# A fused two-layer model kernel on one Trainium2 core: the experts' groups in turns, two experts at a time

## The chip, the core and the metric

The program runs on one core of one Trainium2 chip. The metric is the device time of one execution in microseconds. The core has TensorE (PE, with its weight loads in a row of their own, PEld), VectorE (DVE), ScalarE (ACT), GpSimd (POOL), and SyncE (SP), which here issues nearly all DMAs. Sixteen DMA engines share each transfer.

## The reference

Two layers over 256 tokens of width 1024, all in fp32. Each layer has a mixer of four branches (a sparse attention, an RWKV-7 scan, an mLSTM and a forgetting attention), gated and merged. The first layer then has a dense feed-forward, the second a mixture of eight experts, of which each token takes two. The change touches the mixture alone:

```
logits = t @ router
top_v, top_i = top_k(logits, 2);  top_p = softmax(top_v)
gate = sum(one_hot(top_i, 8) * top_p)
for e in range(8):
    y = y + gate[:, e:e+1] * ((silu(t @ w1[e]) * (t @ w3[e])) @ w2[e])
```

The matrices w1 and w3 of an expert are 1024x3584, w2 is 3584x1024: 42 MiB for one expert, 336 MiB for the eight, read once from HBM.

## The kernel before, in words

**The weights' stream.** All weights lie in HBM as one stream of pieces of 1 MiB (128 partitions x 2048 fp32). An expert has 42 of them: seven groups of 512 hidden columns with 4 pieces each (w1 and w3 together), and then 14 pieces of w2. SyncE loads them two at a time (2 MiB, `load_pair`) into a ring of nine pair slots (`RING_EXPERT` = 18 pieces). `PAIR_SLOTS` is the order in which the slots are first filled: five of them as soon as the second layer's mixer is merged, three as the ring of the layer before is left, and the ninth after the router's logits, as it lies where the router's input was. From then on each load waits until both pieces that were in its slot are used (semaphore `piece_used`, counted by TensorE).

**The places.** Tokens are routed (`route`), the experts are sorted by how many tokens they have, and each sits at one of eight places: even places are wide (`HOLD` = 96 tokens), odd ones narrow (64 tokens). The expert that sits first is always expert 0, so its weights can be loaded before the routing is known; for the others SyncE waits for `placed` and reads the expert's number. If a place holds too few tokens, a second section (`over_`) runs; here it doesn't.

**One expert** (`expert`, L1308): `gather` picks its tokens by a matmul with a 0/1 matrix and VectorE scales them into `hsel`. Then seven times `up` (L1263): for 8 chunks of the width, `side_by_side` (L1250) multiplies the tokens by the weights. In a wide place the tokens are three blocks of 32 columns, each against 256 weight columns in four column strips of the array (12 matmuls); in a narrow place one block of 64 against 512 in two strips (2 matmuls). A fp32 matmul is two instructions in the trace. ScalarE takes the silu, VectorE the product, `turn` (L1279) transposes it one group later, and ScalarE copies it to `actT`. After the seventh `up` TensorE gathers the next expert's tokens, and `down` (L1288) does the 28 blocks of w2. The result (`yexp`) is copied out, split into a high and a low fp32r part (ScalarE, then VectorE), and `scatter` (L1229) returns it to the tokens with three fp32r products for each half of the width and each half of the tokens; `add` puts it on the residual. The scatters of an expert stand behind the first and second `up` of the next one; those of the last expert stand alone at the end, before the last norm and the store.

The queues run in program order: each of TensorE, ScalarE, VectorE and SyncE goes through the experts in the order above, and the semaphores tie them together. While routing and gathering wait, `keep_busy` (L686 to L690) gives TensorE fp32 matmuls whose results nobody reads.

Of the kernel before, what the change touches and what calls it, by code (L numbers as in the profile page):

```python
# [22 lines left out]
P = 128  # L23
# [126 lines left out]
RING, RING_EXPERT, RING_OVER = 5, 18, 14  # L150
# [7 lines left out]
PAIR_SLOTS = list(range(PAIRS_LOW + 1, PAIRS)) + sorted(range(PAIRS_LOW), key=lambda i: LEFT_AT[i]) + [PAIRS_LOW]  # L158
# [16 lines left out]
OVERS = len(OVER_PLACE)  # L175

# [90 lines left out]
def build(nc, x_in, stream, small_in, row_in, const_in, final_in, out):  # L267
# [59 lines left out]
    placed[0] = placed_ring + PAIRS_LOW * 2 * PIECE  # L327
    hsel = place("hsel", [P, KC, HOLD], F32)
    actT = place("actT", [P, EXP_BLOCKS, HOLD], F32)

    pickT_h, pickT_l = const_r[:, 640:896], const_r[:, 896:1152]
    assert placed[0] <= arena_at and placed[0] + 2 * PIECE > arena_at
# [136 lines left out]
    pick = area(TT, HOLD)  # L469
    pickg = area(TT, P)  # L470

    yexp_l = arena_r[:, top[0]:top[0] + D]
    yexp = area(D)
    yexp_h = (arena_r[:, top[0]:top[0] + 512], const_r[:, 128:640])
    area(512)
# [11 lines left out]
    key, ranked = over[:, 0:8], rtmp[:, 0, 0:8]  # L487
    final_g = small[:, 0:D]
# [40 lines left out]
    def _(sp):  # L529
# [24 lines left out]
        def load_pair(p, j, n, before, e=None):  # L554

            if before is not None:
                sp.wait_ge(sem("piece_used"), before + 2 if e is None else e * EXP_PIECES + (before + 2))
            src = stream[n:n + 2] if p is None else stream[bass.ds(p * EXP_PIECES + (FIRST_EXPERT + j), 2)]
            sp.dma_start(pair(n), src.rearrange("a p n -> (a p n)").rearrange("(p n) -> p n", p=P)).then_inc(piece_in(n), 16)
# [3 lines left out]
        for j in range(0, EXP_PIECES, 2):  # L563
            n = FIRST_EXPERT + j
            left = LEFT_AT[pair_slot(n)]
            if j < RING_EXPERT and pair_slot(n) > PAIRS_LOW:
                load_pair(None, j, n, None)
            elif j < RING_EXPERT and pair_slot(n) == PAIRS_LOW:
                sp.wait_ge(sem("router_logits"), 1)
                load_pair(None, j, n, None)  # L570
            elif j < RING_EXPERT and left < FIRST_EXPERT - 1:
                load_pair(None, j, n, left - 1)
            else:
                if not drained_out:
                    drained(sp, 1, "out1b")
                    drained_out = True
                load_pair(None, j, n, n - RING_EXPERT if j >= RING_EXPERT else None)
        sp.wait_ge(sem("placed"), 1)
        for i in range(1, EXPERTS):
            expert = sp.value_load(place_i[0:1, i:i + 1], min_val=0, max_val=EXPERTS - 1)  # L580
            for j in range(0, EXP_PIECES, 2):
                n = FIRST_EXPERT + i * EXP_PIECES + j
                load_pair(expert, j, n, n - RING_EXPERT)
# [3 lines left out]
        with sp.If(more > 0):  # L587
            sp.wait_ge(sem("main_down"), EXPERTS)
# [12 lines left out]
    def _(pe):  # L601
# [84 lines left out]
        def keep_busy(b, n):  # L686


            for _ in range(n):
                mm(pb[b][:, 0:256], c_("before"), c_("masks"), start=True, stop=True)  # L690
# [523 lines left out]
        def gather(tag, wide):  # L1214

            width = HOLD if wide else P // 2
            for b in range(2):
                for j in range(4):
                    k = 4 * b + j
                    for tt in range(TT):  # L1220
                        ins = mm(pb[2 + b][:, j * width:j * width + width], xn[:, tt, k * P:k * P + P], pick[:, tt, 0:width],  # L1221
                                 start=tt == 0, stop=tt == 1)
                ins.then_inc(sem(tag + "gathered"), 1)
            width = HOLD if wide else P
            for tt in range(TT):
                ins = nc.tensor.transpose(pb[7][0:width, tsl(tt)], pickg[:, tt, 0:width], ident)
            ins.then_inc(sem(tag + "gathered"), 1)

        def scatter(tag, s, wide, tt):  # L1229

            if wide:
                for half in range(2):
                    if tt == 1:
                        pe.wait_ge(sem(tag + "added"), s * 4 + (half + 1))
                    o, hs, cols = pb[4 + half][:, :], slice(0, HOLD), slice(half * 512, half * 512 + 512)
                    mm(o, pickT_h[hs, tsl(tt)], yexp_h[half][hs, :], start=True, stop=False)
                    mm(o, pickT_h[hs, tsl(tt)], yexp_l[hs, cols], start=False, stop=False)
                    mm(o, pickT_l[hs, tsl(tt)], yexp_h[half][hs, :], start=False, stop=True).then_inc(sem(tag + "scattered"), 1)
                return

            if tt == 1:
                pe.wait_ge(sem(tag + "added"), s * 4 + 2)
            for lhs, rhs in ((pickT_h, yexp_h[0]), (pickT_h, yexp_l), (pickT_l, yexp_h[0])):
                for half in range(2):
                    hs = slice(64 * half, 64 * half + 64)
                    ins = mm(pb[4 + half][:, :], lhs[hs, tsl(tt)], rhs[hs, 0:512], start=rhs is not yexp_l and lhs is pickT_h, stop=lhs is pickT_l)
                    if lhs is pickT_l:
                        ins.then_inc(sem(tag + "scattered"), 1)

        def side_by_side(bank0, lhsT, rhs, wide, first, last):  # L1250
# [7 lines left out]
            else:  # L1258
                for half in range(2):
                    ins = smm(pb[bank0][64 * half:64 * half + 64, :], lhsT[:, 0:64], rhs[:, 512 * half:512 * half + 512], first, last)  # L1260
            return ins

        def up(tag, first, wide, k, g, e):  # L1263

            if g >= 2:
                pe.wait_ge(sem(tag + "act"), k * EXP_GROUPS + (g - 1))
            for c in range(KC):
                n = first + 4 * g + c // 2
                if c % 4 == 0:
                    arrived(n, e)  # L1270
                ins = side_by_side(2 * (g % 2), hsel[:, c, :], raw(n).rearrange("p (k n) -> p k n", k=2)[:, c % 2, :],
# [7 lines left out]
        def turn(tag, wide, k, g):  # L1279

            pe.wait_ge(sem(tag + "act"), k * EXP_GROUPS + (g + 1))
            if g >= 1:
                pe.wait_ge(sem(tag + "actT"), k * EXP_GROUPS + g)
            for j in range(THIRDS if wide else 2):
                ins = nc.tensor.transpose(pb[6][:, j * P:j * P + P], act[:, g % 2, j * P:j * P + P], ident)  # L1285
            ins.then_inc(sem(tag + "turned"), 1)

        def down(tag, first, wide, k, e):  # L1288

            for c in range(EXP_BLOCKS // 2):  # L1290
                n = first + 4 * EXP_GROUPS + c
                if c % 2 == 0:
                    arrived(n, e)
                    pe.wait_ge(sem(tag + "actT"), k * EXP_GROUPS + (c // 2 + 1))
                for i in range(2):
                    b = 2 * c + i
                    at = b if wide else 4 * (b // 4) + 2 * (b % 2) + b % 4 // 2
                    ins = side_by_side(4, actT[:, at, :], raw(n).rearrange("p (k n) -> p k n", k=2)[:, i, :],
                                       wide, b == 0, b == EXP_BLOCKS - 1)
                if c < EXP_BLOCKS // 2 - 1:  # L1300
                    ins.then_inc(sem("piece_used"), 1)
            ins.then_inc(sem(tag + "down"), 1)
            pend[0] = 1

        def yexp_ready(tag, s):
            pe.wait_ge(sem(tag + "yexp_lo"), s + 1)

        def expert(tag, first, wide, before, after, k, s, e=None):  # L1308

            pe.wait_ge(sem(tag + "hsel"), k + 1)  # L1310
            up(tag, first, wide, k, 0, e)
            if s is not None:
                yexp_ready(tag, s)
                scatter(tag, s, before, 0)
            up(tag, first, wide, k, 1, e)
            turn(tag, wide, k, 0)
            if s is not None:
                scatter(tag, s, before, 1)
            for g in range(2, EXP_GROUPS):
                up(tag, first, wide, k, g, e)  # L1320
                turn(tag, wide, k, g - 1)
            if after is not None:
                pe.wait_ge(sem(tag + "pick"), k + 2)
                pe.wait_ge(sem(tag + "pickT"), k + 1)
                gather(tag, after)
            turn(tag, wide, k, EXP_GROUPS - 1)
            if s is not None:
                pe.wait_ge(sem(tag + "added"), s * 4 + 4)
            down(tag, first, wide, k, e)
# [3 lines left out]
        pe.wait_ge(sem("main_pick"), 1)  # L1333
        gather("main_", WIDE[0])
        keep_busy(6, 2)
        for i in range(EXPERTS):
# [1115 lines left out]
```

## Time and profile before

| | us |
|---|---|
| median of 3 runs | 1685.98 |
| lowest and highest | 1683.12 and 1688.79 |
| the profiled execution, its own time | 1682.87 |
| its span, first to last instruction | 1681.1 |
| busy in the span: PE / DVE / ACT | 1617.6 / 612.4 / 447.4 |

The span is cut into 40 slices of 42 us in the profile's page. The mixture of experts is the second half: the first expert weights are asked for at 798.8 us, and the last piece is used at about 1665 us. Matmul ends are modelled, so busy time of PE isn't PE at its peak; what TensorE costs is better read from the distance between starts in the timeline, and what the DMAs cost from the bytes moved in a stretch and from the time at which a transfer's user starts.

### The profile page before, as it was taken

To read this page: it belongs to the slowest core of one execution; us is meant where nothing else is said; L and a number is where in the kernel's file an instruction comes from. 1 tells how busy PE (TensorE), PEld (TensorE's weight loads), DVE (VectorE), ACT (ScalarE), POOL (GpSimd) and SP (SyncE) were. 2 spreads that over 40 slices of the span, in tenths; PEclk is the share of its full clock that TensorE was granted. 3 is DMA by queue.
4 is the path that set the end of the run, shared out by engine and by line. 5 is a ranking of instruction groups with operands and counts; after the bars stand their busy time and mean duration, and the time that the engine had idled before them with its cause. 6 is when DMAs were issued, how large, how long until landed. Compare 5 with 4: busy or idle time off the path is not lost.

```text
span 1681.1 us, 34749 instructions
## 1 busy us (share of the span) xinstructions
PE 1617.6 (96%) x15676; PEld 1091.0 (65%) x15676; DVE 612.4 (36%) x1036; ACT 447.4 (27%) x693; POOL 32.3 (2%) x27
## 2 busy tenths in 40 slices
PE   6999999999999999999999999999999999899995
PEld 6977767799988977777866534565345643356431
DVE  3667685645544677775510010101111010010101
ACT  3554533544533555533300000000100010000101
POOL 0000030000000000030000000000000000000000
PEclk9989999999999989999999999999999999999998
DMA  6423413345653423413989999999999999999993
GB/s 253 176 101 126 150 52 126 140 178 186 228 204 145 176 101 127 150 53 125 409 320 382 363 423 427 426 426 424 427 428 425 425 425 428 427 425 425 426 428 164
DMA packets 41108, 472.75 MB, mean 281 GB/s; under 512 B 4544, under 2 KB 4544, under 8 KB 5632
## 3 DMA queue, kind: packets, MB, share of 16 engines
q1 hardware_dynamic: 40592, 468.86, 69.2%
q8 instruction: 126, 2.06, 0.5%
q0 software_dynamic: 368, 1.65, 0.2%
q14 instruction: 22, 0.18, 0.0%
HBM read 469.44 MB, written 1.05 MB: 280 GB/s over the span
## 4 chain that ended last, share of the span: by engine, by line
PE 82%; DMA 9%; DVE 5%; ACT 2%; issue 1%; SPq 0%; DVEq 0%; ACTq 0%
PE bank L608 69%; DMA pairs_high<-stream 6%; DMA pairs_low<-stream 2%; DVE ring_a_r L1708 1%; PE bank L1221 1%; DVE arena L1708 1%; PE bank L1285 1%; PE bank L690 1%; PE bank L984 1%; DVE arena L1714 1%; PE bank L895 1%; ACT high_a L1378 1%; DMA smalls<-small 1%; PE bank L804 1%; PE bank L976 1%
## 5 line engine op out<-in xcount | busy, mean ns | idle before, releaser
L608 PE MATMUL bank<-pairs_high,hsel 128*32 128x256 f32 (+1 forms) x4320 | 334.6, 408 | 4.2 <-DMA pairs_high<-stream 4.2
L608 PEld LDWEIGHTS bank<-pairs_high,hsel 128*32 128x32 f32 (+1 forms) x4320 | 161.9, 113 | 161.2 <-issue 83.3
L1708 DVE TENSOR_TENSOR ring_a_r<-ring_a,high_a 128x2048 fp32r<-128x2048 f32 x82 | 188.0, 2296 | 125.0 <-ACT high_a L1378 124.9
L1708 DVE TENSOR_TENSOR arena<-arena,bank 128x256 f32<-128x256 f32 (+2 forms) x122 | 44.5, 392 | 465.7 <-ACT arena L1631 452.9
L1378 ACT ACTIVATE high_a<-ring_a 128x2048 fp32r<-128x2048 f32 x82 | 157.1, 1916 | 135.8 <-PE bank L608 117.0
L608 PE MATMUL bank<-pairs_high,actT 128*32 128x256 f32 (+1 forms) x2048 | 165.0, 413 | 7.3 <-DMA pairs_high<-stream 7.3
L608 PE MATMUL bank<-hT_h,ring_a_r 128*128 128x256 f32 (+1 forms) x592 | 167.4, 283 | 0.0
L608 PE MATMUL bank<-high_a,hT_h 128*128 128x512 f32 (+1 forms) x416 | 165.0, 397 | 0.8 <-issue 0.8
L608 PE MATMUL bank<-pairs_low,hsel 128*32 128x256 f32 (+1 forms) x1952 | 161.9, 415 | 0.2 <-DMA pairs_low<-stream 0.2
L608 PE MATMUL bank<-ring_a_r,hT_h 128*128 128x512 f32 (+1 forms) x416 | 159.7, 384 | 0.0
L608 PE MATMUL bank<-high_a,hT_l 128*128 128x512 f32 (+1 forms) x416 | 159.6, 384 | 0.0
L1631 ACT ACTIVATE arena<-bank 128x256 f32<-128x256 f32 (+1 forms) x84 | 26.2, 346 | 474.9 <-PE bank L608 474.9
L608 PEld LDWEIGHTS bank<-pairs_high,actT 128*32 128x32 f32 (+1 forms) x2048 | 78.1, 114 | 90.7 <-issue 40.2
L608 PEld LDWEIGHTS bank<-pairs_low,hsel 128*32 128x32 f32 (+1 forms) x1952 | 74.1, 114 | 79.3 <-issue 44.1
L608 PE MATMUL bank<-hT_h,high_a 128*128 128x256 f32 (+1 forms) x416 | 119.0, 286 | 3.4 <-DVE hT_l L1714 3.2
L608 PE MATMUL bank<-hT_l,high_a 128*128 128x256 f32 (+1 forms) x416 | 117.6, 283 | 0.0
L608 PEld LDWEIGHTS bank<-hT_h,ring_a_r 128*128 128x128 f32 (+1 forms) x592 | 113.0, 191 | 0.0
L608 PEld LDWEIGHTS bank<-high_a,hT_h 128*128 128x128 f32 x416 | 79.4, 191 | 19.6 <-issue 5.1
L608 PEld LDWEIGHTS bank<-high_a,hT_l 128*128 128x128 f32 x416 | 79.1, 190 | 16.1
L608 PEld LDWEIGHTS bank<-ring_a_r,hT_h 128*128 128x128 f32 x416 | 79.4, 191 | 15.1 <-issue 1.0
L608 PE MATMUL bank<-pairs_low,actT 128*32 128x256 f32 (+1 forms) x1088 | 81.3, 405 | 4.8 <-DMA pairs_low<-stream 4.8
L608 PEld LDWEIGHTS bank<-hT_h,high_a 128*128 128x128 f32 (+1 forms) x416 | 79.2, 190 | 5.0 <-DVE hT_l L1714 3.9
(324 smaller groups left out, 1790.3 us busy)
## 6 DMA issues: line engine op xcount, KB each, us to landing
pairs_high<-stream SPq DMA_DIRECT2D x113, 2048.0 KB, 27.5
pairs_low<-stream SPq DMA_DIRECT2D x55, 2048.0 KB, 27.4
ring_a<-stream SPq DMA_DIRECT2D x107, 1024.0 KB, 4.8
consts<-const SPq DMA_DIRECT2D x1, 1079.0 KB, 7.1
resid<-x SPq DMA_DIRECT2D x1, 1024.0 KB, 5.0
y<-xn SPq DMA_DIRECT2D x2, 512.0 KB, 2.7
smalls<-small SPq DMA_DIRECT2D x1, 824.5 KB, 10.7
smalls<-small POOLq DMA_DIRECT2D x1, 824.5 KB, 7.1
```

The source lines that it names most:

```text
L608: ins = mm(o, lhsT, rhs, start=start, stop=stop)
L690: mm(pb[b][:, 0:256], c_("before"), c_("masks"), start=True, stop=True)
L804: ins = nc.tensor.transpose(bank(ep)[:, j * P:j * P + P], src[:, tt, h, sblk * P:sblk * P + P], ident)
L895: mm(o, foxq[ps, j, tsl(tt)], foxk[ps, j, 0:ns], start=True, stop=False)
L976: ins = mm(bank(ep)[cs, (q % 4) * 64:(q % 4) * 64 + 64], levd[j % 2][cs, q, :], Xd[cs, q, :], start=True, stop=True)
L984: ins = mm(bank(ep)[cs, (q % 4) * 64:(q % 4) * 64 + 64], lhs[cs, q, :], rhs[cs, q, :], start=True, stop=True)
L1221: ins = mm(pb[2 + b][:, j * width:j * width + width], xn[:, tt, k * P:k * P + P], pick[:, tt, 0:width], start=tt == 0, stop=tt == 1)
L1285: ins = nc.tensor.transpose(pb[6][:, j * P:j * P + P], act[:, g % 2, j * P:j * P + P], ident)
L1378: a(high(n), raw(n), ACT.Copy).then_inc(sem("split_hi"), 1)
L1631: ins = a(sil[:, g % 2, to].rearrange("p (a n) -> p a n", n=P), cols, ACT.Silu)
L1708: return v.tensor_tensor(o, i0, i1, op)
L1714: return v.scalar_tensor_tensor(out=o, in0=i0, scalar=s, in1=i1, op0=op0, op1=op1, **k)
```

## The change

- The experts are no longer done one after the other. They go in four pairs of a wide and a narrow place, and the unit is a turn: one group's `up` (4 pieces) or one group's `down` (2 pieces). In a pair the wide and the narrow place take turns: wide up 0, narrow up 0, wide up 1, and so on, then the downs in the same way. `TURNS` is written out at the top, and TensorE, ScalarE, VectorE and SyncE follow it.
- In the first pair the wide place (expert 0) is four groups ahead: wide up 0 to 3, then narrow up 0, wide up 4, narrow up 1, ..., so that the last four downs of the narrow place stand alone. The first 16 pieces are expert 0's, so that they don't need the routing; `placed` is waited for at piece 16 (`AHEAD`).
- The ring has eight pair slots and not nine (`RING_EXPERT` = 16). `hsel` and `actT` now lie where the router's input was, and each has a narrow twin (`hsel_n`, `actT_n`). All five high slots are filled at once when the mixer is merged; no slot waits for the router.
- Tokens of both places are gathered together, ahead of the first pair and after the last `up` of each pair.
- The results aren't split: `scatter_pair` does one fp32 matmul for the wide place and one for the narrow place into the same bank, for each half of the width and of the tokens, once per pair. The copies to fp32r parts (`yexp_high`, the subtractions to `yexp_l`, `pickT_h`, `pickT_l`) are gone.
- `keep_busy` multiplies another constant.

```
-RING, RING_EXPERT, RING_OVER = 5, 18, 14
+RING, RING_EXPERT, RING_OVER = 5, 16, 14
-PAIR_SLOTS = list(range(PAIRS_LOW + 1, PAIRS)) + sorted(range(PAIRS_LOW), ...) + [PAIRS_LOW]
+PAIR_SLOTS = list(range(PAIRS_LOW, PAIRS)) + sorted(range(PAIRS_LOW), ...)
...
+UP, DOWN = "up", "down"
+TURNS = []
+for _p in range(EXPERTS // 2):
+    _lead = 4 if _p == 0 else 0
+    _wide = [(UP, True, g) for g in range(EXP_GROUPS)] + [(DOWN, True, g) for g in range(EXP_GROUPS)]
+    _narrow = [(UP, False, g) for g in range(EXP_GROUPS)] + [(DOWN, False, g) for g in range(EXP_GROUPS)]
+    _pair = _wide[:_lead]
+    for _w, _n in zip(_wide[_lead:] + [None] * _lead, _narrow):
+        _pair += [_t for _t in ((_n, _w) if _lead else (_w, _n)) if _t]
+    TURNS.append(_pair)
+AHEAD = 16
...
+        for p, turns in enumerate(TURNS):              # SyncE
+            ...
+            for t, (kind, wide, g) in enumerate(turns):
+                for i in range(0, 4 if kind == UP else 2, 2):
+                    ...
+                        before = n - RING_EXPERT
+                    if m == AHEAD:
+                        sp.wait_ge(sem("placed"), 1)
+                        experts[1] = sp.value_load(place_i[0:1, 1:2], ...)
+                    load_pair(experts[0 if wide else 1], ..., n, before)
...
+        def scatter_wide(half, tt, alone):
+            return mm(pb[4 + half][:, :], pickT[0:HOLD, tsl(tt)], yexp[0:HOLD, half * 512:half * 512 + 512], start=True, stop=alone)
+        def scatter_narrow(half, tt):
+            hs = slice(64 * half, 64 * half + 64)
+            return mm(pb[4 + half][:, :], pickT_n[hs, tsl(tt)], yexp_n[hs, :], start=False, stop=True)
+        def scatter_pair(p, tt):
+            for half in range(2):
+                if tt == 1:
+                    pe.wait_ge(sem("main_added"), p * 4 + half + 1)
+                scatter_wide(half, tt, False)
+                scatter_narrow(half, tt).then_inc(sem("main_scattered"), 1)
...
+        def gather_pair(p):
+            pe.wait_ge(sem("main_pick"), p + 1)
+            ...
+            gather("main_", True, 0, pick)
+            gather("main_", False, 2, pick_n)
+            turn_weights("main_", 3, 0, pickg)
+            turn_weights("main_", 3, T, pickg_n)
...
+        def experts_pair(p):
+            for t, (kind, wide, g) in enumerate(TURNS[p]):
+                if kind == UP:
+                    ...
+                    up("main_", n0, wide, 2 * (u % 2))
+                else:
+                    ...
+                    down("main_", n0, wide, g)
+                if t and TURNS[p][t - 1][0] == UP:
+                    ...
+                    turn("main_", TURNS[p][t - 1][1], before % 2)
+                if p and t < TT:
+                    if t == 0:
+                        yexp_ready(p - 1)
+                    scatter_pair(p - 1, t)
+                if t == last_up + 1 and p + 1 < len(TURNS):
+                    gather_pair(p + 1)
...
+        def choose_pair(p):                             # VectorE
+            choose(True, slice(2 * p, 2 * p + 1))
+            choose(False, slice(2 * p + 1, 2 * p + 2)).then_inc(sem("main_pick"), 1)
```

## Rows read from the trace of the kernel before

**Rows 1.** The page, slices of 42 us: share of the DMA engines, and bytes moved.
```profile
DMA  6423413345653423413989999999999999999993
GB/s 253 176 101 126 150 52 126 140 178 186 228 204 145 176 101 127 150 53 125 409 320 382 363 423 427 426 426 424 427 428 425 425 425 428 427 425 425 426 428 164
```
**Rows 2.** Windows: stretch, length, busy us (count) per engine, clock, DMA share, GB/s.
```profile
844.00:858.00 14.00, 14.00 (x240) 8.90 (x242) 1.18 (x3) 0.55 (x2) 0.00 (x0) 1.00 0.55 207
858.00:962.00 104.00, 104.00 (x1847) 63.16 (x1843) 5.94 (x19) 6.39 (x20) 0.00 (x0) 1.00 0.96 372
980.00:1646.00 666.00, 653.18 (x7658) 324.23 (x7657) 69.98 (x167) 54.54 (x150) 0.00 (x0) 1.00 1.01 426
1646.00:1660.00 14.00, 10.93 (x48) 3.18 (x48) 0.00 (x0) 0.00 (x0) 0.00 (x0) 1.00 0.48 205
```
**Rows 3.** Timeline of SyncE: start, us, issues of loads merged, count.
```profile
798.76 2.48 SPq L559 DMA_DIRECT2D pairs_high<-stream  x5
...
851.49 10.69 SPq L559 DMA_DIRECT2D pairs_high<-stream  x3
...
963.98 8.93 SPq L559 DMA_DIRECT2D pairs_high<-stream  x3
```
**Rows 4.** Every load of a pair (line L559): us from issue to landing.
```profile
DMA to landing us min/median/max: 7.7/27.4/40.2
```
**Rows 5.** Timeline of TensorE up to expert 0: start, us, instructions merged.
```profile
835.84 5.43 PE L690 MATMUL bank<-consts 128*128 128x256 f32 x24
841.22 3.81 PE L1221 MATMUL bank<-arena,xn 128*128 128x96 f32 x32
844.87 0.38 PE L1226 MATMUL bank<-consts_r,arena 128*96 128x128 f32 x2
845.08 1.03 PE L690 MATMUL bank<-consts 128*128 128x256 f32 x4
846.04 16.18 PE L608 MATMUL bank<-pairs_high,hsel 128*32 128x256 f32 x296
```
**Rows 6.** Timeline of VectorE there: the choice of the first place's tokens.
```profile
840.12 1.04 DVE L1711 TENSOR_SCALAR arena<-consts,arena 128x96 f32<-128x96 f32 x4
```
**Rows 7.** Timeline of TensorE: start of expert 1, then expert 2 (wide) up to expert 3.
```profile
962.73 2.37 PE L608 MATMUL bank<-pairs_high,hsel 128*64 128x512 f32 x10
...
1068.45 10.57 PE L608 MATMUL bank<-pairs_high,hsel 128*32 128x256 f32 x192
1078.95 0.55 PE L1285 MATMUL bank<-consts_r,arena 128*128 128x128 f32 x3
1079.43 10.57 PE L608 MATMUL bank<-pairs_high,hsel 128*32 128x256 f32 x192
...
1158.51 5.36 PE L608 MATMUL bank<-pairs_high,actT 128*32 128x256 f32 x96
1163.80 7.09 PE L608 MATMUL bank<-pairs_high,hsel 128*64 128x512 f32 x32
```
**Rows 8.** Timeline of TensorE in expert 5 (narrow), where it comes to wait for DMAs.
```profile
1390.92 7.09 PE L608 MATMUL bank<-pairs_high,hsel 128*64 128x512 f32 x32
...
1398.31 7.09 PE L608 MATMUL bank<-pairs_low,hsel 128*64 128x512 f32 x32
...
1442.92 3.65 PE L608 MATMUL bank<-pairs_low,actT 128*64 128x512 f32 x16 [1.24 <-DMA pairs_low<-stream]
1447.81 3.65 PE L608 MATMUL bank<-pairs_low,actT 128*64 128x512 f32 x16 [1.24 <-DMA pairs_low<-stream]
```
**Rows 9.** Timeline from the last arrival on, TensorE and VectorE.
```profile
1661.26 3.65 PE L608 MATMUL bank<-pairs_low,actT 128*64 128x512 f32 x16 [1.23 <-DMA pairs_low<-stream]
...
1664.96 0.69 DVE L2263 COPY arena<-bank 128x512 f32<-128x512 f32 x1 [33.34 <-PE bank L608]
...
1670.53 1.29 DVE L1708 TENSOR_TENSOR resid<-resid,bank 128x512 f32<-128x512 f32 x2 [1.16 <-PE bank L1246]
```

More of the change, by code:

```diff
@@ L487, in build @@
     key, ranked = over[:, 0:8], rtmp[:, 0, 0:8]
+    assert top[0] <= ARENA
+    assert [SMALL[w][0] for w in ("w_uq", "w_qidx", "w_uv")] == [0, 512, 768] and SMALL["w_uv"][1] == 256
     final_g = small[:, 0:D]
@@ L1212, in route, with gather @@
             mm(pb[5][:, 2 * E1:3 * E1], c_("ones")[:, 0:P], took[:, 1, :], start=False, stop=True).then_inc(sem("ranks"), 1)
-        def gather(tag, wide):
+        def gather(tag, wide, bank0, chosen):
             width = HOLD if wide else P // 2
[L1217 to L1224, printed above, removed]
-            for tt in range(TT):
-                ins = nc.tensor.transpose(pb[7][0:width, tsl(tt)], pickg[:, tt, 0:width], ident)
-            ins.then_inc(sem(tag + "gathered"), 1)
@@ L1229, in scatter @@
[L1229 to L1248, printed above, removed]
+            here = 4 if wide else KC
@@ new lines, in gather, with turn_weights @@
+            for k in range(KC):
+                at = k % here * width
+                for tt in range(TT):
+                    ins = mm(pb[bank0 + k // here][:, at:at + width], xn[:, tt, k * P:k * P + P], chosen[:, tt, :],
+                             start=tt == 0, stop=tt == 1)
+                if k % here == here - 1:
+                    ins.then_inc(sem(tag + "gathered"), 1)
+        def turn_weights(tag, bank_, at, chosen):
+            width = chosen.shape[2]
+            for tt in range(TT):
+                ins = nc.tensor.transpose(pb[bank_][0:width, at + tt * P:at + tt * P + P], chosen[:, tt, :], ident)
+            ins.then_inc(sem(tag + "turned_weights"), 1)
@@ L1305, in yexp_ready, with turn @@
[L1305 to L1329, printed above, removed]
+        def turn(tag, wide, i):
+            for j in range(THIRDS if wide else 2):
+                ins = nc.tensor.transpose(pb[6][:, j * P:j * P + P], act[:, i, j * P:j * P + P], ident)
+            ins.then_inc(sem(tag + "turned"), 1)
@@ new lines, in over_gather, with over_scatter, over_turn @@
+        def over_gather():
+            gather("over_", True, 2, pick)
+            turn_weights("over_", 7, 0, pickg)
+        def over_scatter(s, tt):
+            for half in range(2):
+                if tt == 1:
+                    pe.wait_ge(sem("over_added"), s * 4 + (half + 1))
+                scatter_wide(half, tt, True).then_inc(sem("over_scattered"), 1)
+        def over_turn(k, g):
+            pe.wait_ge(sem("over_act"), k * EXP_GROUPS + (g + 1))
+            if g >= 1:
+                pe.wait_ge(sem("over_actT"), k * EXP_GROUPS + g)
+            turn("over_", True, g % 2)
@@ L1347, in _ @@
             pe.wait_ge(sem("over_pick"), 1)
[L1348 removed]
+            over_gather()
             for half in range(2):
@@ L2287, in gate_up @@
             ins.then_inc(sem(tag + "act"), 1)
-        def expert(tag, wide, before, k, s, following):
-            hsel_in(tag, wide, k)
-            if s is not None:
-                yexp_in(tag, s, before)
-            for g in range(1, EXP_GROUPS + 1):
-                gate_up(tag, wide, k, g - 1)
-                if s is not None and g <= TT:
-                    add(tag, s, g - 1)
-                if g == TT:
-                    ve.wait_ge(sem(tag + "pickT_hi"), k + 1)
-                    rows = slice(0, HOLD if wide else P)
-                    tt_(pickT_l[rows, :], pb[7][rows, 0:T], pickT_h[rows, :].bitcast(F32), ALU.subtract).then_inc(sem(tag + "pickT"), 1)
-                if g == 4:
-                    following()
@@ L2314, in _ @@
-        yexp_in("main_", EXPERTS - 1, WIDE[-1])
+        hsel_pair(0)
+        for p, pair in enumerate(TURNS):
+            if p:
+                yexp_pair(p - 1)
+            for t, (kind, wide, g) in enumerate(pair):
+                if kind == UP:
+                    ve.wait_ge(sem("main_silu"), TURN_UP[p][t] + 1)
+                    gate_up("main_", wide, TURN_UP[p][t] % 2)
+                if p and t < TT:
+                    add("main_", p - 1, t)
+                if t == 8 and p + 1 < len(TURNS):
+                    ve.wait_ge(sem("main_turned_weights"), 2 * p + 2)
+                    choose_pair(p + 1)
+            if p + 1 < len(TURNS):
+                hsel_pair(p + 1)
```

358 lines of the change are left out of this document (206 added, 152 removed).

## The prediction, written before the changed kernel ran

> **What bounds the kernel now.** I read the page's slices first, then the windows, then the timelines of SyncE and TensorE. In the slices [rows 1] the second half of the span differs from the first: from the twentieth slice on the DMA engines are nearly full, at about 426 GB/s. So I treat the mixture of experts as a stream of 168 loads of 2 MiB that has to come in, and ask where the DMA engines were not full. The windows answer [rows 2]. From 980 to 1646 us they are full (426 GB/s, share 1.01): nothing that TensorE saves there counts. Before that there are two losses. (a) From 844 to 858 us they move 207 GB/s: 14 x (1 - 207/426) = 7.2 us lost. The ring is full, and the next load waits until TensorE has used the first pair (issue at 851.49, expert 0 starts at 846.04) [rows 3, 5]. (b) From 858 to 962 us, 372 GB/s: 104 x (1 - 372/426) = 13.2 us lost, because expert 0 is wide and TensorE the slower one: it runs from 846.04 to 962.73 [rows 5, 7], 116.7 us for 42 MiB, which the DMAs bring in 103.4 us at 426 GB/s. At the end TensorE waits for each load, and the last arrival is used at 1661.26, the last matmul's result is copied at 1664.96 and the last addition ends at 1671.82 [rows 9]. In the last 14 us the share is 0.48: some DMA engines are through earlier than others, and the last arrival is that of the slower ones.
>
> **The slow engines' pace.** Expert 1's start frees the 21st pair, so the 30th load is issued at 963.98 [rows 3]. With no backlog it lands 7.7 us later [rows 4], at 971.7. The 168th is used at 1661.26. That is 689.6/138 = 5.00 us per load over the whole stretch, against 4.89 between neighbouring arrivals [rows 8] and 4.92 from 2.097 MB at 426 GB/s. I use 5.00, the only one of the three that was measured over the distance which the forecast has to cover.
>
> **What a turn costs TensorE** (start to start): wide up 10.98 with the transposes of one group (1068.45 to 1079.43, of which the up 10.50), wide down 5.29 for one group (1158.51 to 1163.80) [rows 7], narrow up with transposes 7.39 (1390.92 to 1398.31), narrow down 3.65 at most [rows 8]. A gather of one place 3.65 and its two transposes 0.21 [rows 5].
>
> **Term 1, TensorE starts later.** Before the first up both places are chosen and gathered. VectorE needs four more operations, at 0.26 each 1.04 [rows 6]; the choice was ready just as keep_busy ended at 841.22, so TensorE waits that long. Then the narrow gather, 3.65, and two more transposes, 0.21 [rows 5]. The scaling of the wide tokens lies beside the narrow gather. Sum 4.9: the first up starts at 850.9 and not at 846.04. Bounds: 3.9 (the choice hidden) and 6.5 (the narrow scaling and the copies of the weights, none hidden; these are waited for only at the second up, 10.5 us later).
>
> **Term 2, the ring is 2 MiB smaller.** The eighth slot is full 4.92 us before the ninth was; the 9th load can no longer go ahead of the first use. So loss (a) becomes 7.2 + 4.9 + 4.9 = 17.0 us. Bounds: 16 to 19.
>
> **Term 3, expert 0 is slow only for four groups.** The 17th to 32nd pieces are issued as wide ups 0 to 3 free them, at TensorE's pace: 4 x 10.50 + 3 x 0.47 = 43.4 us for what the DMAs bring in 39.4. After that a narrow and a wide up cost 18.4 for 8 MiB (19.7 to 20.0), a pair of downs 8.9 (9.8 to 10.0), so the DMAs stay behind TensorE. Loss (b) of 13.2 becomes about 4. TensorE's joint gather, 7.7, comes after 7 narrow ups (a gain of 2.6 each), 3 wide ups (-1.0) and 4 wide downs (-0.3): 14.0 in hand, nothing lost. The wait for `placed` on SyncE has long been met when the 9th load's slot comes free, and the loads queued behind it wait for that slot anyway.
>
> **Terms 1 to 3 together**, by the slow engines' pace: narrow up 0 starts at 850.9 + 43.4 = 894.3, and the 16th load is issued 1.25 us later, as the 30th was after expert 1's start [rows 3, 7]: 895.5. It lands at 903.2, and the 168th 152 x 5.00 = 760 us later: 1663.2, 1.9 later than before. By 4.92 it would be 0.8: what the even turns give back is what the later start and the smaller ring take.
>
> **Term 4, the end.** The last wide down (5.29) is longer than the 4.89 between arrivals, so the last narrow one starts 0.4 late. Then the narrow result is copied, 0.69, and eight fp32 matmuls of 512 columns go, four for each half of the tokens. keep_busy shows 5.38/24 = 0.224 us for an instruction of 256 columns [rows 5], two make a matmul of 256 columns, so 0.90 for one of 512: 7.2 for the eight. With the last addition (0.69) and two latencies of 0.1 the end is 8.8 us after the start of the copy; before it was 6.86 (1664.96 to 1671.82) [rows 9]. So +1.9, bounds 0.5 and 3 (the nearest rows are the old scatter's fp32r ones, which go into these 6.86). Norm and store follow as before.
>
> **Edits at nothing.** The splitting copies of ScalarE and VectorE go; they lay beside an up of 7 to 10 us, except at the very end, where they are in the 6.86. Gathers are as many as before. The scatters of pairs 0 to 2 cost more (4 x 0.90 behind each of two ups), but in a stretch full of DMA. What covers this is TensorE's reserve. Without any wait pair 0 costs 7 x (10.98 + 7.39) + 7 x (5.29 + 3.65) + 7.7 = 198.9, pairs 1 and 2 7.2 more, pair 3 no gather and 198.4: from 850.9 it is through at 1660.4, the stream's last use at 1663.6 + 3.65 = 1667.2. Reserve 6.8 us (with a narrow down at 3.5, 10.9). Below that everything is free; each us beyond it counts in full.
>
> **A rule against the change.** Going from the wide expert's last down to the narrow one's first up costs nothing to see: 96 instructions at 10.50/192 make 5.25, and the distance is 5.29 [rows 7], so 0.04. The transposes at 1078.95 change the tiling twice: 0.48 for three instructions. The Trainium skill, "TensorEngine Tiling (Array Packing)", Key Properties, says that a change of the tiling mode drains TensorE. By the row the 55 new direct changes among downs cost 2 us inside the reserve and the sum stays; by a full drain of some tenths each it would be the first rival.
>
> **Sum.** 1.9 + 0.4 + 1.9 = +4.2 on the profiled execution (1682.87, of which 1681.1 span): 1687.1. That execution is 3.1 below the median of the runs shown. As it is the difference that I forecast, the median should go from 1685.98 to about 1690; I say 1689.5, since the pace of 5.00 is the upper one of three.
>
> **Rivals.**
> - TensorE becomes the bound (slower). Place: the 112 turns, with narrow and wide strips, transposes and fp32 scatters in between. Price: all beyond the reserve of about 7 to 11 us; if each of the 55 direct changes and 56 transposes costs 0.2 more, 22 us, the end is some 13 later: 1702. For it: the reserve is small in the first pair. Against: the 0.04 above, and that the old kernel already changes the tiling at each group.
> - The stream's pace changes (either side). Two experts are read in turns and fewer slots are in flight. 152 loads at 4.92 and not 5.00 make -12: about 1678. At 5.05, +8: 1697. For the fast side: 4.89 is seen between arrivals. Against: both are blocks of 2 MiB in one queue as before, and the 5.00 holds whichever expert is read.
> - The start isn't later: if the gap is no longer than before and TensorE's start only 4 late, the gain of term 3 shows alone, 13.2 - 4 - 4 less term 4's 2.3, about -3: 1683. Against: an eighth slot can't hold a ninth load.
>
> **How the numbers follow.** A measurement tells no change from one of 0.3%, here 5.1 us. Forecast 0.65, TensorE bound 0.12, pace faster 0.08, pace slower 0.07, start not later 0.08. Terms 1 to 4 with their bounds give +1 to +8, so of the forecast's 0.65 about 0.42 lies within 0.3% and 0.23 above. With the rivals: faster 0.11, same 0.50, slower 0.39. Range for the time: 1681 (part of the fast sides) to 1699 (part of TensorE bound); the forecast's own is 1686 to 1694.
>
> **What would show it.** Right: the first up at 851, the DMA engines idle from 841 to 858, share 1.0 from 895 on, TensorE waiting for arrivals in the last downs, and the end after the last matmul 1.9 longer. Wrong: TensorE without waits to the end (first rival), a distance per load other than 5.00 (second), a gap under 12 us (third).

## The result: 0.29% slower

| | before | changed |
|---|---|---|
| median of 20 runs, us | 1683.62 | 1688.18 |
| lowest and highest | 1677.52, 1690.72 | 1683.12, 1694.67 |
| span of the profiled execution | 1681.1 | 1685.1 |

The ratio is 1.0029, with a 95% interval of 1.0016 to 1.0042. 4.6 us between the medians, 4.0 us between the spans; +4.2 was the sum on record. That it is slower is clear of noise; whether by more than 0.3% isn't. The two spans can nearly be laid side by side: the 24 idle instructions at the end of the routing start at 835.84 in the one and at 835.50 in the other, 0.3 us sooner.

**The page of the changed kernel**, in slices of 42 us, as [rows 1]:

```profile
DMA  6424412455654424413969999999999999999992
GB/s 252 176 100 141 145 64 103 152 200 177 243 186 143 161 92 141 144 63 113 404 250 407 427 427 426 428 426 425 426 426 427 426 426 427 426 426 425 427 426 119
```

In the twenty-first slice stands 250 GB/s, where 320 stood, and in the next 407 against 382: the loss at the start is shorter and deeper. The windows of the changed kernel (stretch, length, busy us of each engine, granted clock, DMA share, GB/s), as [rows 2]:

```profile
840.00:858.00 18.00, 17.09 (x217) 13.23 (x219) 4.19 (x17) 1.93 (x3) 0.00 (x0) 1.00 0.12 30
858.00:894.00 36.00, 36.00 (x643) 21.11 (x637) 1.89 (x7) 3.05 (x11) 0.00 (x0) 1.00 0.98 377
894.00:980.00 86.00, 86.00 (x976) 39.35 (x974) 6.46 (x21) 7.46 (x21) 0.00 (x0) 1.00 1.01 425
980.00:1646.00 666.00, 663.00 (x7827) 320.33 (x7823) 49.47 (x123) 46.03 (x133) 0.00 (x0) 1.00 1.01 426
```

The gap costs 18 x (1 - 30/426) = 16.7 us, and the four wide ups of expert 0 that follow, where TensorE is the slower one, cost 36 x (1 - 377/426) = 4.1. From 894 us on the DMA engines are full. The timelines around these places, first SyncE, then TensorE up to the first wide ups and the first narrow one (start, us, instructions merged, and the idle time before them with what ended it), as [rows 3, 5]:

```profile
798.37 2.43 SPq L588 DMA_DIRECT2D pairs_high<-stream  x5
805.66 17.84 SPq L588 DMA_DIRECT2D pairs_low<-stream  x3
856.05 21.65 SPq L588 DMA_DIRECT2D pairs_high<-stream  x5
```
```profile
835.50 5.43 PE L721 MATMUL bank<-consts 128*128 128x256 f32 x24
841.84 7.36 PE L1252 MATMUL bank<-arena,xn 128*128 128x96 f32 x64 [0.91 <-DVE arena L1806]
849.04 0.60 PE L1261 MATMUL bank<-consts_r,arena 128*96 128x128 f32 x4
849.47 1.03 PE L721 MATMUL bank<-consts 128*128 128x256 f32 x4
850.43 11.86 PE L639 MATMUL bank<-pairs_high,hsel 128*32 128x256 f32 x216
...
893.72 7.09 PE L639 MATMUL bank<-pairs_high,hsel_n 128*64 128x512 f32 x32
```

The first up starts at 850.43 instead of 846.04, behind two gathers and a wait of 0.91 for the second place's choice. The ninth load goes out at 856.05, as the eight slots are full. In the kernel before it went out at 832.58, the first of the six merged in this line of SyncE's timeline there:

```profile
832.58 40.58 SPq L559 DMA_DIRECT2D pairs_high<-stream  x6
```

And the end of the changed kernel, as [rows 9]: TensorE's timeline over the last four turns, with VectorE's copy of the narrow result, the first scatters and the last addition:

```profile
1646.78 5.39 PE L639 MATMUL bank<-pairs_high,actT 128*32 128x256 f32 x96 [2.07 <-DMA pairs_high<-stream]
1652.10 3.65 PE L639 MATMUL bank<-pairs_low,arena 128*64 128x512 f32 x16
1656.56 5.39 PE L639 MATMUL bank<-pairs_low,actT 128*32 128x256 f32 x96 [0.80 <-DMA pairs_low<-stream]
1661.87 3.65 PE L639 MATMUL bank<-pairs_low,arena 128*64 128x512 f32 x16
...
1665.58 0.69 DVE L2365 COPY consts<-bank 128x512 f32<-128x512 f32 x1 [1.01 <-PE bank L639]
...
1666.41 1.10 PE L1265 MATMUL bank<-arena,consts 96*128 96x512 f32 x2 [0.89 <-DVE consts L2365]
1667.44 1.12 PE L1269 MATMUL bank<-consts 64*128 64x512 f32 x2
1668.49 1.13 PE L1265 MATMUL bank<-arena,consts 96*128 96x512 f32 x2
...
1674.93 0.69 DVE L1803 TENSOR_TENSOR resid<-resid,bank 128x512 f32<-128x512 f32 x1 [1.42 <-PE bank L1269]
```

The last narrow down starts 0.6 us later than before (1661.87 against 1661.26). From the copy's start to the last addition's end it is 1675.62 - 1665.58 = 10.0 us, where it was 6.86. These are 0.6 and 3.2 of the 4.0 us; the last 0.2 lies between the last addition and the norm. So the middle, 800 us of another order of work, is nearly a draw, and most of the visible loss is in the last 10 us. Spans of single executions differ by more than this (the 20 runs of each kernel spread over 12 to 13 us), so the parts below are read from stretches inside a profile.

The page's waits of TensorE in the mixture, changed kernel (who waited for whom: us, times, longest):

```profile
PE bank L639 <- DMA pairs_high<-stream: 3.7, 3, 2.1
...
PE bank L639 <- DMA pairs_low<-stream: 0.8, 1, 0.8
```

Before, the same two lines were 11.5 (10 times) and 5.0 (5 times). TensorE now waits for no load until 1625 us: the stream and TensorE are bounds at almost the same level.

### The profile page after: what moved, and what is told of

The parts are those of the page before. It is cut to its first block, busy times and chain, and to the rows that moved or that the text cites. A ratio compares the mean times of both kernels' runs of the same rounds, so it can differ in the third digit from the quotient of the medians.

```text
span 1685.1 us, 34654 instructions
## 1 busy us (share of the span) xinstructions
PE 1636.7 (97%) x15644; PEld 1085.9 (64%) x15644; DVE 590.9 (35%) x996; ACT 440.3 (26%) x681; POOL 32.3 (2%) x27
## 3 DMA queue, kind: packets, MB, share of 16 engines
q0 software_dynamic: 368, 1.65, 0.3%
HBM read 469.44 MB, written 1.05 MB: 279 GB/s over the span
## 4 chain that ended last, share of the span: by engine, by line
PE 88%; DVE 5%; DMA 3%; ACT 2%; issue 1%; SPq 0%; DVEq 0%; ACTq 0%
PE bank L639 74%; DMA pairs_low<-stream 2%; PE bank L1252 2%; PE bank L1302 1%; DVE ring_a_r L1803 1%; DVE arena L1803 1%; PE bank L1269 1%; PE bank L1265 1%; PE bank L1015 1%; DVE arena L1809 1%; ACT high_a L1472 1%; PE bank L926 1%; DMA smalls<-small 1%; PE bank L835 1%; PE bank L721 1%
## 5 line engine op out<-in xcount | busy, mean ns | idle before, releaser
L639 PE MATMUL bank<-pairs_high,hsel 128*32 128x256 f32 x3168 | 174.7, 380 | 0.0
L639 PEld LDWEIGHTS bank<-pairs_high,hsel 128*32 128x32 f32 x3168 | 100.8, 110 | 70.9 <-issue 5.7
L639 PE MATMUL bank<-pairs_high,hsel_n 128*64 128x512 f32 x576 | 128.6, 596 | 0.0
L639 PE MATMUL bank<-pairs_low,hsel 128*32 128x256 f32 x2208 | 121.9, 379 | 0.0
L639 PE MATMUL bank<-pairs_high,actT 128*32 128x256 f32 x1920 | 107.7, 380 | 3.7 <-DMA pairs_high<-stream 3.7
L639 PEld LDWEIGHTS bank<-pairs_low,hsel 128*32 128x32 f32 x2208 | 70.6, 110 | 48.8 <-issue 2.7
L639 PEld LDWEIGHTS bank<-pairs_high,actT 128*32 128x32 f32 x1920 | 62.2, 110 | 54.8 <-issue 18.8
L639 PEld LDWEIGHTS bank<-pairs_high,hsel_n 128*64 128x64 f32 x576 | 39.5, 137 | 74.5 <-issue 74.5
```

Source lines behind the costliest of these rows:

```text
L639: ins = mm(o, lhsT, rhs, start=start, stop=stop)
```

## The experiments

The theory after the result: (1) what the middle costs is decided by which load is issued when the DMA engines become the bound, and by the pace of 4.99 us per load after that; (2) the end costs what the scatters cost in a row, since nothing covers them there. The rival of (1) is the length of the gap, or TensorE's total work; the rival of (2) is that fp32 matmuls are simply so long. In most of the profiled executions below the granted clock was down during the routing, so stretches are compared from a mark behind it and not from the span's start. Each experiment has one profile, and such stretches can differ by a us or two without any cause in the kernel (see e6); a difference of that size is not taken as shown.

**e1: the kernel before with eight slots.**
```
-RING, RING_EXPERT, RING_OVER = 5, 18, 14
+RING, RING_EXPERT, RING_OVER = 5, 16, 14
```


> The kernel before with eight pair slots and not nine, nothing else. Theory (the loss is decided by which load is issued when the DMA engines become the bound): the gap before the 9th... load grows by one load, and when expert 1 starts at 962.7 only the 29th load is issued and not the 30th, so 139 loads of 4.99 us follow and not 138: +4.9 us, ratio 1.003, last arrival at about 1666. Rival (TensorE is the slower one up to 962 us, so the depth of the ring doesn't matter): ratio 1.000, last arrival 1661.

Measured: ratio 1.0037 (1.0022 to 1.0053). TensorE's timeline in e1 at expert 1's start, and at the last down:

```profile
969.48 7.09 PE L608 MATMUL bank<-pairs_low,hsel 128*64 128x512 f32 x32
...
1672.44 3.65 PE L608 MATMUL bank<-pairs_high,actT 128*64 128x512 f32 x16 [1.23 <-DMA pairs_high<-stream]
```

703.0 us between them; before it was 1661.26 - 962.73 = 698.5. So one slot less costs 4.4 us, though TensorE is the slower one all through expert 0: one load fewer is ahead when the stream becomes the bound. From e1's first up (852.80) to expert 1's start it is 116.7 us, as before, so nothing of it is lost in expert 0. The theory stands (4.99 expected), the rival falls.

**e2: the first pair one after the other.**
```
-    _lead = 4 if _p == 0 else 0
+    _lead = 14 if _p == 0 else 0
```


> The changed kernel, but in the first pair the wide place does all its 14 turns before the narrow one begins. Theory (turns give back what TensorE's slow stretch of expert 0 cost the stream): narrow up 0 starts at about 964 us as the 29th load's turn comes, 139 loads of 4.99 us follow: last arrival about 1666.9 against 1661.4, +5.5 us, ratio 1.006. Rival (the alternation in pair 0 brings nothing, since TensorE has the same work to do in either order and is busy to 1621 us): ratio 1.003 as the changed kernel.

Measured: ratio 1.0068 (1.0042 to 1.0093), 1696.41 us. The first up of e2 starts at 856.58, its last narrow down at 1674.31: 817.7 us, against 1661.87 - 850.43 = 811.4 in the changed kernel, so +6.3 (5.5 expected). The ratio's interval leaves out the rival's 1.003. In e2 the windows show the loss over the whole of expert 0 again (as before, 104 us at 372; in e2 the first 4 of these us still belong to the gap, as the ninth load goes out at 862.03):

```profile
858.00:962.00 104.00, 104.00 (x1877) 61.27 (x1873) 6.24 (x22) 6.67 (x21) 0.00 (x0) 1.00 0.94 365
```

Taking turns in the first pair is worth some 6 us; TensorE's work is the same in both orders.

**e3: the narrow gather behind the first wide up.**
```
-        gather_pair(0)
+        pe.wait_ge(sem("first_pick"), 1)
+        gather("main_", True, 0, pick)
         keep_busy(6, 2)
...
+                if t == 0 and p == 0:
+                    pe.wait_ge(sem("main_pick"), 1)
+                    gather("main_", False, 7, pick_n)
+                    turn_weights("main_", 5, 0, pickg)
+                    turn_weights("main_", 5, T, pickg_n)
```


> The changed kernel, but the first pair's narrow tokens are gathered behind wide up 0 and not before it. The first up starts at about 845.5 and not at 850.4. Theory (what counts is when the 16th load is issued, at narrow up 0): the gather's 4.0 us only move behind wide up 0, narrow up 0 starts at 892.8 instead of 893.7, gain 0.9 us, ratio 1.0024. Rival (what counts is the length of the gap before the 9th load): gain 4.9 us, ratio 1.000.

Measured: ratio 1.0031 (1.0011 to 1.0050), which leaves out 1.000. In the timeline of e3 the routing's 24 idle instructions start at 842.74 (835.50 in the changed kernel), the first up at 852.83, and

```profile
863.32 3.79 PE L1252 MATMUL bank<-arena,xn 128*128 128x64 f32 x32
...
900.40 7.09 PE L639 MATMUL bank<-pairs_high,hsel_n 128*64 128x512 f32 x32
...
1667.74 3.65 PE L639 MATMUL bank<-pairs_low,arena 128*64 128x512 f32 x16
```

From those idle instructions to the first up: 10.1 us, in the changed kernel 14.9. To narrow up 0: 57.7 against 58.2. To the last down: 825.0 against 826.4. So the first up comes 4.8 us sooner and the gap is that much shorter, but narrow up 0 comes only 0.6 sooner (0.9 expected) and the last down 1.4. The rival's 4.9 falls. Whether anything is gained isn't shown: the ratio is no better than the changed kernel's 1.0029, and e6 below, with the same late gather, doesn't repeat the 1.4. Work that TensorE does behind the first up instead of before it delays the later loads instead of the ninth.

**e4: the scatters in another order.**
```
             for half in range(2):
                 if tt == 1:
                     pe.wait_ge(sem("main_added"), p * 4 + half + 1)
                 scatter_wide(half, tt, False)
+            for half in range(2):
                 scatter_narrow(half, tt).then_inc(sem("main_scattered"), 1)
...  (behind the last pair: four banks, the wide ones without waiting for the narrow result)
+        for tt in range(TT):
+            for half in range(2):
+                scatter_wide(half, tt, False, 2 * tt)
+        pe.wait_ge(sem("main_yexp_n"), len(TURNS))
+        for tt in range(TT):
+            for half in range(2):
+                scatter_narrow(half, tt, 2 * tt).then_inc(sem("main_scattered"), 1)
```


> The changed kernel with the fp32 scatters in another order: the wide matmuls of both halves, then the narrow ones of both halves next to each other; at the end the four wide ones are in four banks and run while the narrow result is copied. Theory (each of the eight matmuls costs 1.05 us and not 0.88 because wide and narrow ones alternate in the array's tiling, and the two narrow halves can run side by side): from the copy's start to the last addition 7.1 us instead of 10.0, and TensorE's waits for DMAs near the end grow from 4.5 to about 13 us without giving any time: -2.9 us, ratio 1.0012. Rival (1.05 us is what a fp32 matmul of 512 columns costs with its weight load): 9.2 us for the end, -0.8 us, waits unchanged.

Measured: ratio 1.0005 (0.9985 to 1.0024), 1684.29 us. The end of e4's timeline, TensorE and VectorE:

```profile
1667.99 3.70 PE L1265 MATMUL bank<-arena,consts 96*128 96x512 f32 x8
1668.11 0.69 DVE L2372 COPY consts<-bank 128x512 f32<-128x512 f32 x1 [1.01 <-PE bank L639]
...
1671.62 1.99 PE L1269 MATMUL bank<-consts 64*128 64x512 f32 x8
1672.79 2.48 DVE L1810 TENSOR_TENSOR resid<-resid,bank 128x512 f32<-128x512 f32 x4 [3.98 <-PE bank L1269]
```

Wide instructions one behind the other start 0.43 us apart (0.86 for a matmul); the eight narrow ones take 1.99 us altogether, which is less than eight times 0.43: the two halves run side by side. The end is 1675.27 - 1668.11 = 7.2 us instead of 10.0. In the changed kernel a wide and a narrow matmul in turns start 1.05 us apart (1667.44 to 1668.49 above), so each change between the full and the 64-row form costs 0.2 us. e4 changes the banks as well as the order, but the bank isn't what costs: in the changed kernel a wide and a narrow matmul of one half go into the same bank and the next half's into another, and all steps behind the first are 1.05 or 1.06. The Trainium skill, "TensorEngine Tiling (Array Packing)", Key Properties, says that a change of the tiling mode drains TensorE. The trace agrees in that each change costs 0.2 us here; a drain itself isn't seen in it. TensorE's waits for loads grew from 4.5 to 10.3 us (about 13 expected) and gave next to no time: from the first up (853.42) to the last down (1664.41) it is 811.0 us against 811.4. The ratio's interval holds the theory's 1.0012 and the rival's -0.8 us too; what decides between them is the end in the profile, 7.2 against 9.2.

**e5: the end hidden in the gaps.** In the last pair the wide downs are four groups ahead, and the four wide scatters stand behind the narrow downs 4 and 5, two each:
```
+    if _p == EXPERTS // 2 - 1:
+        _pair = _pair[:2 * EXP_GROUPS] + _wide[EXP_GROUPS:EXP_GROUPS + 4]
+        for _w, _n in zip(_wide[EXP_GROUPS + 4:] + [None] * 4, _narrow[EXP_GROUPS:]):
+            _pair += [_t for _t in (_n, _w) if _t]
```


> The regrouped scatters of e4, and in the last pair the wide place's downs go four groups ahead, so that its result is copied and scattered (four fp32 matmuls into four banks, 3.6 us) while the last four narrow downs wait for their loads (1.2 us each). Theory (the end costs time only by what stands behind the last arrival, and in TensorE's gaps a scatter is free): from the copy's start to the last addition 4.4 us instead of 10.0 (7.2 in e4), and no wide down of 5.3 us stands before the last narrow one, 0.4 us: about -6 against the changed kernel, ratio 0.9993. Rival (TensorE is as good as the bound: putting the wide matmuls between the last downs delays these by as much): ratio 1.0005 as e4.

Measured: ratio 0.9992 (0.9974 to 1.0010). The end is 4.4 us as expected (copy at 1669.89, additions done at 1674.28). But the last downs of e5 start 5.5 us apart:

```profile
1655.19 3.65 PE L643 MATMUL bank<-pairs_low,arena 128*64 128x512 f32 x16 [0.79 <-DMA pairs_low<-stream]
1658.77 1.98 PE L1269 MATMUL bank<-arena,consts 96*128 96x512 f32 x4
1660.69 3.65 PE L643 MATMUL bank<-pairs_low,arena 128*64 128x512 f32 x16
```

From the first up (853.63) to the last down (1666.19) it is 812.6 us against 811.4: 1.1 later instead of 0.4 sooner. Two wide matmuls (1.92 us) don't fit into a gap of 1.24. That makes -4.5 by these two stretches (5.6 less at the end, 1.1 more before it), where -6 was expected. The ratio's interval holds the theory and the rival; in the profile each has its part, as the end is short and the last two downs are held up.

**e6: e5 and e3 together.** 

> e5 and e3 together. Theory (the parts are independent: the one moves the stream's last arrival by 1 us, the other what follows it): 1.2 us below e5, ratio 0.9986. Rival: the late gather still brings nothing that can be told: as e5, 0.9993.

Measured: ratio 0.9997 (0.9975 to 1.0019), 1683.07 us. The interval holds both figures, and e5's 0.9992 too: inconclusive. The profile speaks against the theory's 1.2 us. The 24 idle instructions start at 842.70 in e6 and at 838.99 in e5, the last down at 1670.39 and 1666.19: 827.7 us in e6, 827.2 in e5 and, in e3, 825.0. Narrow up 0 comes 57.7 us behind the mark in e6, just as in e3, so the same start of the full stretch was followed by an end that differs by more than the order of the last downs explains (0.6 us for each of the last two).

**e7 and e8: 9.9 us more on TensorE**, ahead of the last gather in the changed kernel and in the one before:
```
+            if p == 3:
+                keep_busy(0, 22)
...  (before)
+                if tag == "main_" and k == 6:
+                    for _ in range(22):
+                        mm(pb[3][:, 0:256], c_("before"), c_("iota"), start=True, stop=True)
```


> The changed kernel with 22 more idle fp32 matmuls of 256 columns on TensorE (9.9 us of work that nobody reads) before the last joint gather. Theory (TensorE's reserve in the changed kernel is only the 4.5 us that it waits for loads at the end): +5.4 us, ratio 1.006, and TensorE waits for no load to the end. Rival (the stream is the bound with the 7 to 11 us reserve of the prediction): at most +3, ratio under 1.005.

> The same 22 matmuls in the kernel before, ahead of the gather for the last expert, where TensorE waits 7.5 us for loads afterwards. Theory (the stream's arrivals set the end, the work is hidden up to these waits): +2.4 us, ratio 1.0014. Rival (it is the total work of TensorE that counts): +9.9 us, ratio 1.006.

Measured: e7 1.0073 (1.0047 to 1.0098), e8 1.0002 (0.9987 to 1.0018). In e7 TensorE waits for no load any more, and from the first up (851.87) to the last down (1667.88) it is 816.0 us, +4.6 (5.4 expected). The rest of e7 comes at its end: from the copy's start (1671.58) to the last addition's end (1687.01) it is 15.4 us and not 10.0, as TensorE's granted clock fell there. So the ratio of e7, close to the theory's 1.006, is not what bears the theory out; the 4.6 us are. Why the clock fell is open. Waiting for no load isn't the condition: the kernel before and e1 waited for every load to the end, and in their profiles the clock falls before the scatters are through, too (0.57 from 1670 to 1671 us before; 1.31 and 1.65 us for six scatter instructions in e1, where before has 0.96 and 1.07). Windows of e7:

```profile
1670.00:1675.00 5.00, 4.11 (x13) 1.18 (x10) 1.65 (x4) 0.33 (x1) 0.00 (x0) 0.98 0.00 0
1675.00:1680.00 5.00, 5.00 (x6) 1.00 (x4) 0.98 (x2) 0.00 (x0) 0.00 (x0) 0.50 0.00 0
```

0.50 is 1.2 GHz, and the scatters go in 2.0 us each; in the changed kernel it stayed at 1.00 up to 1675. In e8 TensorE's waits for loads fell from 16.5 to 8.1 us, and from the first up (848.74) to the last down (1663.52) it was 814.8 us, against 815.2 before. Even the 2.4 us that I expected didn't show: the old kernel hides all of the 9.9 us, the changed one about half. A part of it is in this row of e8, the six narrow downs before the last one, which now wait for nothing:

```profile
1642.83 20.82 PE L608 MATMUL bank<-pairs_high,actT 128*64 128x512 f32 x96
```

They start (1663.52 - 1642.83) / 6 = 3.45 us apart and not 3.65, which is the duration that the row of one gives. Against loads 4.89 apart the room for other work is then 1.44 us a down and not the wait of 1.24 that the profile shows.

**e9: one scatter to a gap.** As e6, but the wide scatters stand one each behind the narrow downs 3, 4, 5 and 6, and `keep_busy(6, 2)` is left out.
```
+                if p + 1 == len(TURNS) and kind == DOWN and not wide and g in (3, 4, 5):
...
+                    scatter_wide((g - 3) % 2, (g - 3) // 2, False, 2 * ((g - 3) // 2))
```


> e6, but the wide scatters go one by one into TensorE's gaps (behind the narrow downs 3, 4 and 5, the fourth behind the last one, while its result is copied), and the four idle instructions before the first up are left out. Theory (in e5 and e6 two wide matmuls, 1.92 us, were put into gaps of 1.2 us and held up the last two downs by 0.7 us each; one, about 1.0 us, fits): the last downs start at the pace of the loads (4.89 us apart), the end from the copy's start stays at 4.4 us. Against the kernel before: +4.0 of the change, -1.2 for the gather, -0.7 for the idle ones, -5.6 and -0.4 for the end, so -3.9 us, ratio 0.9977. Rival (the last downs come from TensorE's total work, and no placing helps): the downs stay 5.5 us apart, ratio as e5, 0.9992.

Measured: 1682.46 us, ratio 0.9983 (0.9966 to 0.9999). The last downs of e9:

```profile
1655.80 3.65 PE L643 MATMUL bank<-pairs_low,arena 128*64 128x512 f32 x16
1659.38 1.13 PE L1269 MATMUL bank<-arena,consts 96*128 96x512 f32 x2
1660.49 3.65 PE L643 MATMUL bank<-pairs_low,arena 128*64 128x512 f32 x16
1664.07 1.13 PE L1269 MATMUL bank<-arena,consts 96*128 96x512 f32 x2
1665.36 3.65 PE L643 MATMUL bank<-pairs_low,arena 128*64 128x512 f32 x16 [0.16 <-DMA pairs_low<-stream]
```

They start 4.7 and 4.9 us apart, at the loads' pace, so the placing did matter. From the copy's start (1669.05) to the last addition's end (1673.64) it is 4.6 us, 4.4 expected. A single wide matmul between two narrow downs takes 1.06 us of TensorE (1654.74 to 1655.80), two took 1.92 in e5: again 0.86 for a matmul and 0.2 once for the changes. The idle instructions that were left out gave nothing: TensorE waited 1.1 us for `hsel` in their place. This version is faster than the changed kernel (the two intervals against the kernel before don't meet), and than the one before by 0.17%, by an interval that only just leaves out 1. It is one of nine experiments, so that last gain is not firmly shown.

## Why the prediction was right, and where its sizes were off

- **The view it rests on** (a stream of 168 loads, and where it wasn't full) held. From the 16th load's landing at about 902.5 to the last at about 1661.5 there are 152 loads: 4.99 us each, 5.00 was used. Both ends of this are estimates (7.7 us behind the 16th load's issue, as in the prediction, and 4.89 behind the arrival before). Counted in the same way from the narrow place's first up on, 139 loads take 4.99 us each in e1 and 5.00 in e2. The runs can't tell a pace of 4.99 from one of 4.92 with some 10 us at the end in which only the slower DMA engines still work (share 0.48 in [rows 2]): all stretches have nearly the same number of loads.
- **Term 1** (+4.9): from the 24 idle instructions to the first up it is 14.9 us and was 10.2, so +4.7, with the wait for the choice at 0.91 (1.04 said). **Term 2** (17.0 lost in the gap): 16.7. **Term 3** (about 4 lost after it): 4.1. Together they were to bring the last arrival 1.9 later. Counted from the same mark, the last narrow down starts 826.4 us later where it was 825.4, so +1.0, of which the wide down before it made 0.4. The arrival is then 0.5 later and not 1.9: 0.01 in the pace, 152 times, is as much, and so is the spread between two profiles. Along the experiments the +1.0 is made up of +4.4 for the slot less (e1), +2.8 from e1 to e2 (the first up 4.7 later, as term 1 has it, then 1.9 less up to the last down), and -6.3 for taking turns in the first pair (e2 to the changed kernel).
- **Term 4** failed in size: +1.9 said, with 3 as its bound, 3.2 measured. 0.90 us for a fp32 matmul of 512 columns was taken from `keep_busy`, a row of one form after another; in turns with the 64-row form it is 1.05. The rule on tiling modes was weighed in the prediction, but only for the direct changes among downs, and there it is small (a wide down to a narrow one 5.32 where 96 instructions make 5.25; back to a wide one 3.59, where narrow downs in a row are 3.45 apart in e8, so about 0.1 a change). The prediction counts 55 such changes; by `TURNS` it is 42 with nothing between two downs of different width. It bites where single matmuls alternate. The two errors, 1.4 too much in the middle and 1.3 too little at the end, cancel. That is luck: the sum (+4.2 said, 4.0 measured) is better than its terms.
- **TensorE's reserve** was put at 6.8 to 10.9 us. The waits left are 4.5, and of e7's 9.9 us 5.3 were hidden, so there is little more. From the 6.8, the 24 scatter matmuls inside the stream at 0.15 more each (3.6 us) and an arrival 1.4 us sooner than forecast take 5.0 off, and the narrow downs at 3.59 and not 3.65 give 1.7 back: 3.5 (the 10.9 already has a narrow down at 3.5 in it). The first rival was so nearer than its chance of 0.12 says: some 5 us more on TensorE would have made it true.
- **The rival "start not later"** was refuted more thoroughly than by the slots alone: e3 has the earlier start and the shorter gap, and they are worth 1.4 us at most.
- Not tried: a ninth slot in the changed kernel, where `hsel` and `actT` now lie in its place. By e1 it would be worth some 4.4 us, an estimate. What makes a load 4.99 and not 4.92 us was not settled either.

## What to carry to other kernels

A stream that fills the DMA engines is judged by one moment: which load is issued when it becomes the bound. Depth of the ring and early work counted here only as far as they moved that moment: a slot less cost 4.4 us, and a start 4.8 us sooner brought 1.4 at most. What stands behind the last arrival is in nobody's shadow: order the last stage so that only its smallest part is left there, and put pieces of the rest into gaps that are longer than they are (one scatter matmul went into a gap for nothing, two held up the next down). Price a matmul from a row that has the same neighbours, not only the same shape.

## What the runs showed of the hardware

- fp32 matmuls of 512 columns: 0.86 us each in a row of the same form (e4, e5), 1.05 when a form of 96 rows and one of 64 alternate (changed kernel), and two of 64 rows on different halves side by side (e4, eight instructions in 1.99 us).
- The granted clock fell to 0.50 (1.2 GHz) during the routing in eight of the eleven profiled executions; before, changed and e7 stayed at 1.00. In e1 it fell between 832 and 834 us, with TensorE busy for all of these 2 us and the 2 before. The same window of the kernel before and of e1:

```profile
834.00:842.00 8.00, 8.00 (x45) 6.75 (x44) 7.22 (x44) 1.49 (x2) 0.00 (x0) 1.00 1.00 426
```
```profile
834.00:842.00 8.00, 8.00 (x25) 6.80 (x24) 4.77 (x38) 1.49 (x2) 0.00 (x0) 0.50 0.94 396
```

  In e1, e2 and e4 the 24 idle instructions then took 8.3 to 8.4 us instead of 5.43; in the other five the clock was back before them. The first up came up to 6.8 us later (e1 against the kernel before), which is more than the whole effect of the change. Why the same stretch runs at one level in one execution and at the other in the next is open.
- The times of single runs go with the mean granted clock: among the 20 of the changed kernel the slowest (1694.67) has 0.984, the fastest (1683.12) 0.992. The two profiled executions that are compared above both have 0.990, so their 4.0 us don't come of it.
